# Exchanging the weight sum and the lo part on VectorE in the feed-forward of a decoder block

**Profiler page.** One profiled execution on the slowest core, in us unless ns is written; L12 is line 12 of the kernel. 1 busy time (PEld: TensorE's weight loads), 2 busy tenths in 40 slices (PEclk: granted clock), 3 DMA queues, 4 the chain that ended last, 5 costly groups with the idle time before them and its releaser, 6 DMA issues.

```text
span 2752.3 us, 39335 instructions
## 1 busy us (share of the span) xinstructions
PE 2714.2 (99%) x14403; PEld 2316.9 (84%) x14403; DVE 2024.4 (74%) x2336; ACT 1356.0 (49%) x1699; POOL 370.1 (13%) x438
## 2 busy tenths in 40 slices
PE   8999999999999999999989999999999999999998
PEld 6888888888888888888768888888888888888887
DVE  7788888886755444433678878878877888787887
ACT  4365555555633322223565555555555555555554
POOL 1000000000110110000001222222222222222213
PEclk9999999999999999999999999999999999999999
DMA  4344444446343334445524888788878887888876
GB/s 178 115 142 128 140 130 137 134 137 218 97 141 115 92 122 142 137 141 179 201 90 153 182 182 162 162 185 176 165 162 189 174 165 165 186 172 164 172 168 245
DMA packets 463024, 429.71 MB, mean 156 GB/s; under 512 B 14915, under 2 KB 359111, under 8 KB 460121
## 3 DMA queue, kind: packets, MB, share of 16 engines
q1 hardware_dynamic: 401144, 300.98, 36.2%
q0 software_dynamic: 51424, 108.72, 22.8%
q10 hardware_dynamic: 10368, 18.88, 1.8%
HBM read 315.28 MB, written 113.25 MB: 156 GB/s over the span
## 4 chain that ended last, share of the span: by engine, by line
PE 93%; DVE 2%; DMA 2%; ACT 1%; issue 1%; POOL 0%; SPq 0%; DVEq 0%; POOLq 0%; ACTq 0%
PE ps L1114 20%; PE ps L864 13%; PE ps L1118 10%; PE ps L868 7%; PE ps L1026 6%; PE ps L1151 5%; PE ps L1152 5%; PE ps L1153 5%; PE ps L747 3%; PE ps L749 3%; PE ps L748 3%; PE ps L719 2%; PE ps L725 2%; PE ps L728 1%; PE ps L707 1%; DMA raw<-in_w_in 1%
## 5 line engine op out<-in xcount | busy, mean ns | idle before, releaser
L1940 POOL DMA_DIRECT2D down_sums<-arena x304 | 261.2, 965 | 907.2 <-ACT arena L1675 882.3
L2557 DVE TENSOR_TENSOR sum_ring<-quads 128x1024 f32<-128x1024 f32 x165 | 202.2, 1225 | 171.8 <-PE ps L1118 137.2
L1631 ACT CAST op_ring<-sum_ring 128x1024 fp32r<-128x1024 f32 x165 | 173.8, 1054 | 272.5 <-DVE sum_ring L2557 272.5
L1984 DVE TENSOR_TENSOR w_lo<-raw,w_hi 128x2048 fp32r<-128x2048 f32 x72 | 164.9, 2290 | 154.6 <-ACT w_hi L1258 152.7
L1114 PE MATMUL ps<-hl,op_ring 128*128 128x512 f32 x1064 | 267.6, 394 | 3.5 <-ACT hl L1609 2.4
L1114 PEld LDWEIGHTS ps<-hl,op_ring 128*128 128x128 f32 x1064 | 194.3, 190 | 40.3 <-ACT hl L1609 2.9
L1258 ACT CAST w_hi<-raw 128x2048 fp32r<-128x2048 f32 x73 | 139.3, 1908 | 163.1 <-PE ps L749 105.4
L2571 DVE TENSOR_TENSOR op_ring<-sum_ring,op_ring 128x1024 fp32r<-128x1024 f32 x165 | 201.0, 1218 | 6.5 <-ACT op_ring L1631 6.5
L1675 ACT COPY arena<-ps 128x512 f32<-128x512 f32 x320 | 178.5, 583 | 53.0 <-PE ps L1153 42.8
L1114 PE MATMUL ps<-h,op_ring 128*128 128x512 f32 x792 | 199.5, 394 | 1.8 <-ACT h L1609 1.3
L1151 PE MATMUL ps<-op_ring,act_hi 128*128 128x512 f32 x480 | 187.6, 391 | 0.1
(11 more groups left out here) (393 smaller groups left out, 6020.3 us busy)
## 6 DMA issues: line engine op xcount, KB each, us to landing
down_sums<-arena POOLq DMA_DIRECT2D x320, 256.0 KB, 6.5
quads<-in_w_in SPq DMA_DIRECT2D x108, 512.0 KB, 4.4
quads<-in_ffn_w_gate SPq DMA_DIRECT2D x88, 512.0 KB, 4.8
quads<-in_ffn_w_up SPq DMA_DIRECT2D x88, 512.0 KB, 4.8
quads<-in_ffn_w_down SPq DMA_DIRECT2D x88, 512.0 KB, 7.9
raw<-in_w_in SPq DMA_DIRECT2D x34, 1024.0 KB, 5.7
raw<-in_w_out SPq DMA_DIRECT2D x24, 1024.0 KB, 5.1
projections<-arena ACTq DMA_DIRECT2D x40, 256.0 KB, 3.2
```

Of the source, the lines that this page charges most:

```text
L1631: act.copy(op_hi[slot], src).then_inc(op_hi_ready, 1)
L1940: pool.dma_start(dst, src, accum_op=ALU.add).then_inc(acc_added[s], 16)
L2557: dve.tensor_tensor(sum_of(i, pos), quads[:, a, :], quads[:, b, :], ALU.subtract if q in (M7, M6) else ALU.add).then_inc(weights_summed, 1)
```

**Old kernel.**

- time, median of 3 runs: 2753.31 us (2751.84 to 2753.53)
- the profiled execution: 2753.88 us, span 2752.3 us
- TensorE busy: 2714.2 us, 99%
- VectorE busy: 2024.4 us, 74%
- ScalarE busy: 1356.0 us, 49%
- chain that ended last: TensorE 93%, VectorE 2%, DMA 2%, ScalarE 1%

**Reference program.**

```python
h = rms_norm(x, norm_ffn_pre[l])
gate = causal_dwconv(jnp.einsum("btd,df->btf", h, ffn_w_gate[l]), ffn_conv_w[l], ffn_conv_b[l])
up = jnp.einsum("btd,df->btf", h, ffn_w_up[l])
ffn_out = jnp.einsum("btf,fd->btd", jax.nn.gelu(gate, approximate=True) * up, ffn_w_down[l])
x = x + rms_norm(ffn_out, norm_ffn_post[l])
```

**Patch.** In each interval VectorE makes the lo part of operand k+2 before the sum of operand k+3, not after it. The operations, their data and their semaphores are the same.

```diff
             def interval(i, k):
 
                 ops = sequence(i)
+                if sequence(i) is not FINAL or k + 2 < len(ops):
+                    lo(i, k + 2)
                 if sequence(i) is not FINAL or k + 3 < len(ops):
                     weight_sum(i, k + 3)
-                if sequence(i) is not FINAL or k + 2 < len(ops):
-                    lo(i, k + 2)
                 p, q = ops[k - 1] if k else (None, None)
```

**Predicted.** TensorE was taken to set the time. Its waits for VectorE, 3.6 us, could be won, but an exchange gives or takes 1.2 us, so the sum was put at -0.3 us: 2753.0 us, range 2750.0 to 2756.0.

**After the run.** About level: a run takes 0.23% more time than it did.

| | before | after |
|---|---|---|
| time, median (range) | 2753.16 us (2751.68 to 2753.61, 14 runs) | 2759.18 us (2758.01 to 2761.37, 14 runs) |
| ratio to before, 95% interval | | 1.0023 (1.0017 to 1.0030) |
| span of the profiled execution | 2752.3 us | 2758.4 us |
| TensorE busy | 2714.2 us | 2717.8 us |
| VectorE busy | 2024.4 us | 2030.7 us |

What follows compares the result with a forecast made beforehand.

Steps and rivals of the forecast that it cites:

- TensorE sets the time in the steady stretch, and the exchange does not reach it there: From 1500 to 1700 us TensorE is busy for all 200.00 us; the exchange adds no work and only moves slack.
- Sum, cast and lo part become a chain of 3.5 us against 2.8 us for a product: For each operand, 1.23 + 1.05 + 1.22 = 3.5 us come before the next sum; TensorE takes 2.8 us per product.
- Where three sums follow each other VectorE falls 1.4 us behind, some 5 us are left, TensorE should not notice: At consecutive sums VectorE loses 0.7 us twice; operands are used at least 8.4 us after their slot frees, so TensorE is unaffected.
- the 5 us that the forecast left over: Behind the cast of operand k+3, some 5 us left of the 8.4 us between its slot coming free and its use.
- The strongest way to a slower end: Late sums delay weight loads; TensorE waits 0.2 us at some 40 pairs, 8 us, 2761 us; slower by over 0.2%: 0.08.
- At the start of the feed-forward an exchange gives or takes one operation, net -0.3 us: Most likely between 1300 and 1500 us, an exchange gives or takes 1.2 us; the sum was put at -0.3 us.
- the three waits that were counted on: Waits of TensorE for VectorE, most likely between 1300 and 1500 us: 1.0 + 1.5 + 1.1 = 3.6 us to be won.

**Why the prediction was wrong.**

The forecast was 2753.0 us, no change; measured were 2759.18 us against 2753.16, slower by 0.23%. **The main cause:** with the lo part first, VectorE makes the sum of one operand, waits for ScalarE to cast just that sum, makes its lo part, and only then the next sum. In the steady stretch this is hidden; in the last ten products, where no down operation lies between, VectorE has hardly any time to spare (before the change it stood there 1.60 us for a load and 0.65 us for TensorE), and the waits, of 1.1 us each, add up until TensorE waits too. That tail took 44.58 us instead of 38.81: 5.8 of the 6.0 us. With the old order put back in those 12 of 381 intervals alone the kernel took 2754.34 us, and the tail was 38.81 us again. With four casts of the tail made twice, the new order took 2.9 us more, and the old order 2753.39 us, as without them.

Point by point:

- *TensorE sets the time in the steady stretch, and the exchange does not reach it there.* Right. From 1500 to 1700 us TensorE was busy for 200.00 of 200 us after the change too, although from 1500 to 2500 us VectorE stood 129.6 us before lo parts (92.7 + 36.9, by the two names of the buffer) waiting for casts, where it had waited mostly for TensorE. (Of its waits for TensorE before sums the forecast counted 117.0 us; with those for the down operations it was 139.2.)
- *Sum, cast and lo part become a chain of 3.5 us against 2.8 us for a product.* Right: the sums followed one another after 3.47 us.
- *Where three sums follow each other VectorE falls 1.4 us behind, some 5 us are left, TensorE should not notice.* This is the step that failed. It counted the lag within one pair only, as if VectorE caught up behind each. That holds where down operations of 5.5 us each lie between the products; I read the slack from 1500 to 1700 us, where VectorE was busy for 161 of 200 us. In the stretch from 2660 to 2720 us it was busy for 53.47 of 60 us before the change, and the rows that I rested on did not look there. VectorE made the first of the last ten sums 2.34 us late, the M6 sum two products on 4.59 us late, and lost two more waits of 1.1 us in the last pair (a third, behind its first sum, only took the place of a lo part made earlier). At the lo part of the fourth of the down operations behind it, it was 6.9 us late (2712.83 against 2705.93). Of the 5 us that the forecast left over, TensorE had 3.6 us to spare where it first waited (before the change the VectorE result ended at 2679.60 us, and the product that needs it started at 2683.21), and 1.0 us at that fourth down operation (lo part ended at 2707.15 us, operation started at 2708.16).
- *The strongest way to a slower end: late sums delay the loads of the next weight blocks, 0.2 us at each of 40 pairs, 2761 us.* The way was there, but at two places and not at 40: at the start (next point), and at the load for the last pair, which handed on a lateness of 4.6 us whole. From 1500 to 2655 us VectorE waited for a load twice, 0.6 and 1.0 us, and TensorE did not wait. At the last pair it may not be the only way, either. With that load left out the kernel still took 2760.33 us; in the profiled execution ScalarE's copies and their transfer, held up by the same late sum, came next, but that transfer was also 2.0 us longer than in the kernel after, and whether that is always so was not shown.
- *At the start of the feed-forward an exchange gives or takes one operation, net -0.3 us.* The sign was wrong. Two of the three waits that were counted on went, 1.0 and 1.5 us, as did one of 0.6 us that was left out, but waits of 2.3 and 0.4 us came. From one product near the start (1429.72 us before, 1429.25 after) to the tail TensorE took 1243.17 us instead of 1242.35: +0.8 us. The mechanism is that of the tail: the last sum of a pair (M6) was made at 1432.55 us instead of 1429.47, the load behind it landed late, and the first sum of the next pair came at 1437.66 us instead of 1435.88. One lo part had been made in the meantime, so VectorE's arithmetic came 0.65 us late in the end, and TensorE's product behind it too (1445.24 against 1444.59 us). With the tail in the old order this is about all that is left (2754.34 against 2753.29 us). The two profiled executions are 6.1 us apart: 5.8 us in the tail and 0.8 us ahead of it, less the 0.5 us by which the kernel after was ahead at that first product.

VectorE stood still although the next sum had its blocks and its slot: the M7 sum of the last pair but one could have been made at 2665.76 us (before the change it was made at 2664.47), and was made at 2668.01, behind the lo part that waited. The Trainium skill, "PSUM — Partial Sum Buffer", in the section "Engine vs sequencer instructions", says of this: "ScalarE/VectorE/GpSimdE queues are strict FIFO." This trace agrees, with 1.11 us at each such wait.

The lower clock that TensorE had for some microseconds at the start after the change is no part of the loss. With the old order put back in intervals 17 to 22 of the last step the start is the same and the clock did not fall, and from the start of the product behind the long wait to the start of the next one it is 4.52 us either way.

What stays open: how much of the loss the load of the last pair would account for with the transfer behind ScalarE's copies as short as in the kernel after, and why the clock fell in some executions and not in others.

**What to carry to other kernels.**

In a pipeline over two engines that work in order, put between an operation and the one that needs its result on the other engine at least one piece of independent work: "sum of the next, then lo part of the last" hid the cast, the same two the other way round put it on the path. Slack has to be read in the stretch where it is smallest, the first and last steps above all, since there the pattern of the loop is cut; an average over the steady part hid a tail of 40 us. And when one wait is taken away and nothing comes back, look for a second one behind the same cause before calling the first harmless.

**What the runs showed of the hardware that was not expected.**

TensorE's clock fell near the start of the feed-forward in the profiled execution of the kernel after. Its timeline:

```profile
1440.72 2.90 PE L1114 MATMUL ps<-h,op_ring 128*128 128x512 f32 x8 [2.27 <-DVE arena L2584]
1443.42 1.91 PE L1118 MATMUL ps<-h,op_ring 128*128 128x256 f32 x8
```

and its busy time and granted clock in two stretches (columns as in the earlier trace rows):

```profile
1440.70:1443.50 2.80, 2.78 (x9) 2.22 (x10) 2.77 (x5) 1.16 (x2) 0.00 (x0) 0.69 0.44 169
1443.50:1446.00 2.50, 2.50 (x12) 2.20 (x11) 2.36 (x4) 0.00 (x0) 0.00 (x0) 0.66 0.00 0
```

After a wait of 2.27 us eight matmuls took 2.90 us and the next eight 1.91 us, where 2.00 and 1.11 us are usual; the mean clock was 0.69 and 0.66, so for part of the time it was at the lower of its two levels, 1.2 GHz, and the rest at 2.4. Before the change the waits there were shorter (0.98, 0.56, 1.46 and 1.06 us, with work between), and the clock was 1.00 in the same stretches. In the tail no such fall is seen, though TensorE waited there too (1.26 us at most, clock 1.00).

The long wait alone does not explain the fall. Of the six profiled executions with the new order at the start four show it, after waits of 2.18 to 2.57 us. Two do not, with the clock at 1.00 after waits of 2.25 and 2.36 us: the kernel with the old order in 17 to 22, and the one with a load left out. The first of them read:

```profile
1440.69 2.11 PE L1114 MATMUL ps<-h,op_ring 128*128 128x512 f32 x8 [2.25 <-DVE arena L2584]
...
1445.21 2.11 PE L1114 MATMUL ps<-hl,op 128*128 128x512 f32 x8 [1.46 <-DVE arena L2600]
```

Nor did the fall cost time. From the first of these rows to the second it is 4.52 us at full clock; in the kernel after it is 4.52 us too, from 1440.72 to 1445.24 us, with the slower matmuls where the wait of 1.46 us was. In both the second product starts 0.05 us after the VectorE result that it needs (L2600, which ended at 1445.16 and 1445.19 us).

The load of the last pair's blocks took between 3.7 and 5.9 us from the end of the sum that frees them, in executions whose loads are the same (4.5 before, 5.2 after, 5.9 and 4.5 with half the old order, 3.7 with the doubled casts); so the first sum of the last pair came up to 1.4 us later for it than with the 4.5 us from before the change, and up to 0.8 us sooner.
